# First stage of a hybrid decoder layer re-ordered, with a second buffer for the convolution's product

**Profiler page.** The page is one execution under the profiler, slowest core; times in us unless marked ns, Lnnn a source line. Parts: engine busy times, 40 slices in busy tenths (PEclk is TensorE's granted clock), DMA queues, the critical chain, the costliest instruction groups (busy, mean ns, idle before and its releaser), DMA issues. The chain is left out here.

```text
span 1723.0 us, 28695 instructions; the slowest of 8 cores (1702.0 to 1723.0 us)
## 1 busy us (share of the span) xinstructions
PE 1172.8 (68%) x8126; PEld 650.5 (38%) x8126; DVE 960.3 (56%) x1957; ACT 757.8 (44%) x1547; POOL 296.4 (17%) x382
## 2 busy tenths in 40 slices
PE   2472927668664679677777578678678687455995
PEld 0231503334332345344444345344344444242442
DVE  0139582254765466567466566576576676363554
ACT  0022220233236476466476466475466566240332
POOL 2001121100000131031031121031131122110333
PEclk9676969879777799889889889898989888566998
DMA  9940517844221212201212101111101204803243
GB/s 144 141 61 14 61 25 100 115 74 79 32 49 30 57 16 40 64 15 29 63 17 39 51 15 31 61 27 28 64 16 27 65 3 62 185 2 125 103 161 126
DMA packets 56682, 104.24 MB, mean 60 GB/s; under 512 B 29720, under 2 KB 39384, under 8 KB 51928
## 3 DMA queue, kind: packets, MB, share of 16 engines
q0 software_dynamic: 23872, 58.86, 22.2%
q1 hardware_dynamic: 32664, 43.56, 8.2%
HBM read 139.97 MB, written 21.28 MB: 94 GB/s over the span
## 5 line engine op out<-in xcount | busy, mean ns | idle before, releaser
L400 PE MATMUL ps<-xT,wsl 128*128 128x512 bf16 (+2 forms) x3008 | 656.4, 368 | 92.2 <-DMA xT<-xt 38.5
L400 PEld LDWEIGHTS ps<-xT,wsl 128*128 128x128 bf16 x3008 | 269.9, 106 | 326.6 <-issue 171.4
L535 DVE SCALAR_TENSOR_TENSOR acc<-pre,pv_sb,acc 128x512 f32<-128x512 f32 x240 | 190.9, 795 | 26.6 <-POOL pre L576 10.7
L1552 ACT CAST Qb<-ps 128x512 bf16<-128x512 f32 x192 | 112.0, 583 | 116.9 <-PE ps L1406 115.8
L1083 DVE SCALAR_TENSOR_TENSOR mixT<-ubuf,pvh,mixT 128x1024 f32<-128x1024 f32 x120 | 153.2, 1277 | 0.2
L1746 PE MATMUL ps<-xT,mixT 128*128 128x512 bf16 x576 | 127.2, 385 | 2.4 <-PEq L1202 2.4
L1629 DVE TENSOR_TENSOR Yb<-ps,Yb 128x512 bf16<-128x512 f32 x128 | 87.8, 686 | 61.5 <-PE ps L1424 55.9
L1579 ACT ACTIVATE ubf<-ps,btk 128x128 bf16<-128x128 f32 x136 | 49.9, 367 | 160.8 <-PE ps L1494 160.7
L1665 DVE SCALAR_TENSOR_TENSOR Sb<-Sf,glb,ps 128x128 bf16<-128x128 f32 x120 | 41.1, 343 | 101.0 <-PE ps L1508 81.0
L1548 ACT CAST Pb<-ps 128x512 bf16<-128x512 f32 x160 | 94.9, 593 | 0.2 <-PE ps L1413 0.2
L386 POOL DMA_DIRECT2D wsl<-w x61 | 34.9, 573 | 347.0 <-PE ps L400 263.0
(11 more groups left out here) (280 smaller groups left out, 2017.7 us busy)
## 6 DMA issues: line engine op xcount, KB each, us to landing
wsl<-w POOLq DMA_DIRECT2D x61, 512.0 KB, 6.5
xr<-xown SPq DMA_DIRECT2D x9, 1024.0 KB, 7.7
y<-yo SPq DMA_DIRECT2D x9, 1024.0 KB, 4.7
Ss<-sdelta SPq DMA_DIRECT2D x8, 1024.0 KB, 5.0
odelta_s<-Ss SPq DMA_DIRECT2D x8, 1024.0 KB, 4.0
xT<-w_out POOLq DMA_DIRECT2D x16, 512.0 KB, 12.1
xT<-xt POOLq DMA_DIRECT2D x3, 2048.0 KB, 59.9
kvc<-ck POOLq DMA_DIRECT2D x8, 512.0 KB, 7.1
```

Of the source, the lines that this page charges most:

```text
L400: m = e.matmul(out=ps[bank][:, 0:n], lhsT=wt[:, k, :], rhs=xT[:, k, c0:c0 + n], start=k == 0, stop=k == 15)
L535: e.scalar_tensor_tensor(out=acc[n % 2][:], in0=pre[n % 2][:, t_:t_ + 512], scalar=qw, in1=acc[n % 2][:], op0=ALU.mult, op1=ALU.add).then_inc(
L1552: e.copy(out=Qb[k % 2][:], in_=v3(ps[1][:, 0:512])).then_inc(s_aa.sem, s_aa.up("Q", G, k))
```

**Old kernel.**

| what | value |
|---|---|
| measured time, median of 3 | 1730.79 us (1726.76 to 1731.07) |
| profiled execution, own time | 1724.75 us |
| profiled execution, span of the slowest core | 1723.0 us |
| TensorE matmul busy (PE) | 1172.8 us, 68% |
| TensorE weight load (PEld) | 650.5 us, 38% |
| VectorE (DVE) | 960.3 us, 56% |
| ScalarE (ACT) | 757.8 us, 44% |
| GpSimd (POOL) | 296.4 us, 17% |

**Computes.**

```python
proj = jnp.einsum("bld,de->ble", x, w_in)
# conv group
u = glu_a * jax.nn.sigmoid(glu_b)
hc, conv_state = causal_dwconv(u, conv_prev, conv_w)          # depthwise, 31 taps
hc = layer_norm(hc + conv_b, conv_ln_g, conv_ln_b)
out_conv = jax.nn.silu(hc) * jax.nn.silu(conv_gate)
# deltanet group: short conv (4 taps), SiLU, l2 norm of q and k, gated delta rule
beta = jax.nn.sigmoid(beta_in)
g = -jnp.exp(a_log) * jax.nn.softplus(decay_in + dt_bias)
o, s_final = gated_delta_rule(q, k, v, g, beta, s0)
# memory group: attention into 256 memory tokens
p = jax.nn.softmax(einsum("blhd,bmhd->bhlm", mq, mem_k) * (MEM_HEAD_DIM ** -0.5))
out_mem = einsum("blhm,bmhd->blhd", p, mem_v) * jax.nn.silu(mem_gate)
y = layer_norm(ALPHA * x + concat(out_conv, out_dn, out_mem) @ w_out)
```

**Modification.** It changes the list R1 and what must change with it. A second buffer for the product is laid over a part of `mixT` that the gates of blocks 2 and 3 would fill, and those gates come after the last tap. The taps are placed by estimated costs of the rounds, so that VectorE's and TensorE's work advance together, and the taps of the samples become rounds of their own ("tps"). Memory keys and values and some gates come early, the betas after them; the projections of the first head run beside the attention, as do the later "gl". PSUM rotation is over six banks, and two are kept for "mkv" and "small". The two small copies of the convolution's state go from GpSimd to VectorE. The memory tokens are loaded ahead of the last two parts of x.

```diff
+def weave(main):
+    out, have, tap, tps, us = [], -1, 0, 0, 0
+    pe = dve = 0.0
+    total_pe = sum(pe_us(r) for r in main)
+    total_dve = sum(dve_us(r) for r in main) + 124 * 1.6 + 1.6
+    def one():
+        nonlocal tap, tps, us, dve
+        c, j = divmod(tap, 31)
+        if us == c and j >= 8:
+            out.append(("us", c))
+            us += 1
+        out.append(("tap", c, j))
+        dve += 1.35
+        tap += 1
+        while tps < 31 * c + 31 * (j - 7) // 23:
+            out.append(("tps",) + divmod(tps, 31))
+            tps += 1
+            dve += 0.25
+    for r in main:
+        if r[0] == "gl" and r[2] == 0 and r[1] >= 2:
+            while tap < 31 * (r[1] - 1):
+                one()
+        out.append(r)
+        pe += pe_us(r)
+        dve += dve_us(r)
+        if r[0] == "gl" and r[2] == 2:
+            have = r[1]
+        while tap < 31 * (have + 1) and dve < pe * total_dve / total_pe:
+            one()
+    while tap < 124:
+        one()
     return out
 def phase1_rounds():
...
-        if h == 3:
-            return a
-        m = mem_proj(h + 1)
-        return spread(a[:11], m[:3]) + spread(a[11:], m[3:])
+        return spread(beside, a[:12]) + (spread(tile("mq", h + 1), a[12:]) if h < 3 else a[12:])
...
-    fill = [
-        [("bt", j) for j in range(5)] + [("small",)] + stream(k_chunks(0)) + [("rki", 0)],
-        stream(v_chunks(0) + q_chunks(0)) + [("mkv", j) for j in range(4)],
-        [("mkv", j) for j in range(4, 8)] + [("mkT",)] + mem_proj(0) + att(0) + att(1),
-        att(2),
-    ]
-    out = []
-    for c in range(4):
-        out += gl(c) + (spread(fill[c], taps(c)) if len(fill[c]) > 31 else spread(taps(c), fill[c]))
-    return out + spread(ln(0) + ln(1) + ln(2), att(3))
+    g1 = gl(1)
+    k0 = stream(k_chunks(0))
+    main = gl(0) + mkv(0) + tile("cg", 0) + mkv(1) + tile("mg", 0) + mkv(2) + tile("mg", 1) + mkv(3) + g1[:1] + mkv(4) + g1[1:] 
+    main += mkv(5) + tile("cg", 1)[:1] + mkv(6) + tile("cg", 1)[1:] + mkv(7) + [("mkT",)] + [("bt", j) for j in range(5)] + tile("mq", 0) + [("small",)]
+    main += k0[:12] + [("gT",)] + k0[12:] + [("rki", 0)]
+    main += att(0, stream(v_chunks(0)) + gl(2)) + att(1, tile("mg", 2) + gl(3) + tile("mg", 3)) + att(2, stream(q_chunks(0)))
+    return weave(main) + spread(tile("cg", 2) + tile("cg", 3) + ln(0) + ln(1) + ln(2), att(3, []))
...
-BK1 = banks(R1, 0, 8)
+BK1 = banks(R1, 0, 6)
+BK1.update({("mkv", _a, _m): 6 + _m for _a in range(2) for _m in range(2)})
+BK1.update({("small", _m): 6 + _m for _m in range(2)})
...
             ubuf = sb(ph, "ubuf", [128, 1054])
+            ubufs = [ubuf[:], mixT[:, 2:4, :].rearrange("p a n -> p (a n)").bitcast(F32)[:, 0:1054]]
...  gpsimd
-                for i in (2, 3, 4, 5):
+                for i in (2, 3):
                     x_issue(e, i)
+                e.dma_start(out=mT, in_=memt_d[:, :, :]).then_inc(s_mt.sem, s_mt.up(n=16))
...
-                    if r[0] == "us":
-                        c = r[1]
-                        e.wait_ge(s_cd.sem, s_cd.at("glu", c, 2))
-                        e.wait_ge(s_us.sem, s_us.at(c))
-                        e.tensor_scalar(out=usamp[:, :, 30:38], in0=ev(us2[:]), scalar1=0.5, ...)
-                        e.tensor_scalar(out=cst[:], in0=ubuf[:, 1024:1054], scalar1=0.5, ...)
+                    if r in (("gl", 0, 2), ("cg", 0, 2)):
+                        x_issue(e, 4 + int(r[0] == "cg"))
...  scalar
                     elif r[0] == "cg":
+                        if c in (2, 3):
+                            e.wait_ge(s_cd.sem, s_cd.at("tap", 3, 30))
+                            e.wait_ge(s_cd.sem, s_cd.at("cst", 3))
...
                     elif r[0] == "bt":
+                        if r[1] == 0:
+                            e.wait_ge(s_pj.sem, s_pj.at("mkv", 7))
...  vector
-                        if c and j == 0:
-                            e.wait_ge(s_cg.sem, s_cg.at("cst", c - 1))
-                            e.wait_ge(s_cd.sem, s_cd.at("tap", c - 1, 30))
+                        u = ubufs[c % 2]
+                        if c >= 2 and j == 0:
+                            e.wait_ge(s_cd.sem, s_cd.at("cst", c - 2))
+                            e.wait_ge(s_cd.sem, s_cd.at("tap", c - 2, 30))
...
+                    elif r[0] == "us":
+                        c = r[1]
+                        e.tensor_scalar(out=usamp[:, :, 30:38], in0=ev(us2[:]), scalar1=0.5, ...)
+                        e.tensor_scalar(out=cst[:], in0=ubufs[c % 2][:, 1024:1054], scalar1=0.5, ...)
...
+                            e.scalar_tensor_tensor(out=hc, in0=u[:, j:j + 1024], scalar=cw, in1=hc, op0=ALU.mult, op1=ALU.add)
+                    elif r[0] == "tps":
```

More of the change, by code:

```diff
@@ L96, in spread, with pe_us, dve_us @@
         done = upto
+    return out + extra[done:]
+def pe_us(r):
+    return {"gl": (7.8, 7.8, 2.8)[r[2]] if r[0] == "gl" else 0, "cg": 3.2, "mg": 3.2, "mq": 3.2, "bt": 3.5, "small": 9.0, "mkv": 3.0, "mkT": 0.8,
+            "x": 1.1, "sc": 0.7, "pt": 0.6, "pv": 0.6}.get(r[0], 0.0)
+def dve_us(r):
+    return {"tap": 1.35, "tps": 0.25, "gl": 0.7, "small": 9.0, "tp": 0.85, "sc": 0.9, "pt": 0.9, "pv": 0.4, "ss": 0.3, "us": 0.4}.get(r[0], 0.0)
+def weave(main):
[29 more added lines that the diff above has]
+        one()
     return out
@@ L101, in gl, with tile, mkv, att @@
     def gl(c):
[L102 to L110, removed]
+        return [("gl", c, j) for j in range(3)]
+    def tile(nm, i):
+        return [(nm, i, j) for j in range(3)]
+    def mkv(*js):
+        return [("mkv", j) for j in js]
+    def att(h, beside):
         a = []
@@ L233, in banks @@
             k += 1
[L234 to L237, removed]
         elif r[0] == "lns":
@@ L240, in banks @@
             out["ln2", r[1]] = first + (k + 1) % n
[L241 to L244, removed]
             k += 2
@@ L651, in program @@
             s_kvc = [sig("kvc_dma%d" % i) for i in range(2)]
-            s_kvo = sig("okv_dma")
+            s_kvo = [sig("okv_dma%d" % i) for i in range(2)]
             s_cp, s_ca, s_cd, s_cg = sig("conv_pe"), sig("conv_act"), sig("conv_dve"), sig("conv_pool")
@@ L685, in _ @@
                     head_sync(e, r)
-                    if r[0] == "us":
+                    if r == ("gl", 0, 0):
+                        e.dma_start(out=usamp[:, :, 0:30], in_=sconv[0]).then_inc(s_us.sem, s_us.up(0, n=16))
+                    elif r[0] == "us":
                         c = r[1]
-                        if c == 0:
-                            e.dma_start(out=usamp[:, :, 0:30], in_=sconv[0]).then_inc(s_us.sem, s_us.up(0, n=16))
-                        e.wait_ge(s_cg.sem, s_cg.at("cst", c))
+                        e.wait_ge(s_cd.sem, s_cd.at("cst", c))
                         e.dma_start(out=oconv_p[c], in_=cst[:]).then_inc(s_co.sem, s_co.up("p", c, n=16))
                         e.dma_start(out=oconv_s[c], in_=usamp[:, :, 8:38]).then_inc(s_co.sem, s_co.up("s", c, n=16))
-                    elif r[0] == "tap" and r[2] == 30 and r[1] < 3:
+                    elif r[0] == "tps" and r[2] == 30 and r[1] < 3:
                         c = r[1] + 1
@@ L697, in _ @@
                         e.dma_start(out=usamp[:, :, 0:30], in_=sconv[c]).then_inc(s_us.sem, s_us.up(c, n=16))
-                    elif r == ("mkv", 0):
+                    elif r[0] == "gT":
                         e.wait_ge(s_sa.sem, s_sa.at("gS6"))
@@ L705, in _ @@
                             e.wait_ge(s_ma.sem, s_ma.at("kvst", a, mc))
-                            e.dma_start(out=(omk, omv)[a][128 * mc:128 * mc + 128, :], in_=pf[mc][:]).then_inc(s_kvo.sem, s_kvo.up(a, mc, n=16))
+                            e.dma_start(out=(omk, omv)[a][128 * mc:128 * mc + 128, :], in_=pf[mc][:]).then_inc(s_kvo[mc].sem, s_kvo[mc].up(a, n=16))
                 e.wait_ge(s_co.sem, s_co.at("s", 3))
-                e.wait_ge(s_kvo.sem, s_kvo.at(1, 1))
+                for mc in range(2):
+                    e.wait_ge(s_kvo[mc].sem, s_kvo[mc].at(1))
                 e.wait_ge(s_gcd.sem, s_gcd.at("s"))
@@ L718, in _ @@
                 w_issue(e, 2)
-                for i in (2, 3, 4, 5):
+                for i in (2, 3):
                     x_issue(e, i)
+                e.dma_start(out=mT, in_=memt_d[:, :, :]).then_inc(s_mt.sem, s_mt.up(n=16))
                 e.memset(mqm[:], 0.0).then_inc(s_mg.sem, s_mg.up("zero"))
-                nxt = NW
+                nxt, ended = NW, set()
                 for r in R1:
                     head_pool(e, r)
-                    if r[0] == "us":
-                        c = r[1]
-                        e.wait_ge(s_cd.sem, s_cd.at("glu", c, 2))
-                        e.wait_ge(s_us.sem, s_us.at(c))
[L729 to L735, removed]
+                    if r in (("gl", 0, 2), ("cg", 0, 2)):
+                        x_issue(e, 4 + int(r[0] == "cg"))
+                    elif r[0] == "gT":
+                        kvc_issue(e, 0, 0)
```

(47 more changed lines are left out.)

**Forecast.** No engine alone paced the first stage; TensorE lost time waiting for inputs and weights, sums of squares and pn. Terms -50 - 55 + 3, about -102 us, all on the path, gave 1627 us, between 1592 and 1670 us.

**Outcome.** Slower: a run takes 0.92% more time than it did.

The kernel became a little slower: 1743.97 us (median of 7) against 1730.62 us (median of 7). The ratio is 1.0092, with a 95% interval of 1.0063 to 1.0121. The ratio and its interval compare the fast runs alone; in two runs of the kernel after, the cores of one die showed a lower granted clock and the time was 3 to 4% longer. In the profiled execution the slowest core took 1742.3 us.

What follows compares the result with a forecast made beforehand.

Steps and rivals of the forecast that it cites:

- Step 1: TensorE's waits at the three row-sums of squares, 64.4 us together, thin out as taps run beside any projection; 50 us gained.
- Step 2: Memory attention: of TensorE's 83.0 us waiting for pn, 55 gained, with 20 to 40 projection rounds between steps except last head.
- Step 3: Weight waits: 23.7 us at the beta tile goes, as much again returns at eight short memory tiles loaded during x.
- The two gate tiles in the tail: End of the first stage: two gate tiles fill the tail's own waits, about zero effect.
- The small copies moved to VectorE: First stage: the small copies moved to VectorE cost some 3 us.
- The rival that came true: First stage: taps ahead of every softmax and evacuation step, memory tiles starving another 30 us, near 1740 us; slower 0.04.

**Why the prediction was wrong.**

The forecast was 1627 us (1592 to 1670), with a first stage about 102 us shorter. The stage became 18.2 us longer (start of the second stage, mean of eight cores: 560.8 to 579.0 us), and the kernel 0.92%, about 16 us, slower. That a change of this stage reaches the time nearly in full was right.

**The main cause.** The re-ordering moved TensorE's wait from one consumer of VectorE to another. It removed 53.3 us of waiting at the sums of squares and added 45.5 us of waiting at the softmax product of the memory attention (83.4 to 128.9 us). Two waits of 43.37 and 28.55 us show how. The placing rule lets VectorE's estimated work follow TensorE's, but a block's taps can only be placed once its product exists; the taps that are due and cannot be placed are a debt. The products of convolution blocks 2 and 3 come only inside the attention, at 305 and 391 us, and behind each the rule pays its debt in one row, 27 and 17 taps, ahead of the softmax step that TensorE needs next. With the 18.2 us that TensorE waits longer for weights, the change ends on the slow side.

**Step 1, the sums of squares: right in size.** Of the 64.4 us that TensorE waited at the three row-sums of squares, I counted 50 as gained. Measured: 53.3 us. The reason given was wrong in one point: the taps did not stand in a burst before. The list of the kernel before has no more than two in a row between other rounds; VectorE lagged behind TensorE there and was busy for 49.5 of the 50 us from 200 to 250 us. The changed list has no tap at all among the key projections of the first head, and its rows, of 11, 16, 27 and 17 taps, stand elsewhere.

**Step 2, the softmax: the step that failed.** I said that 55 of the 83 us of waiting on pn, the softmax product, would go because 20 to 40 rounds of projections stand between the steps of a head. The wait grew by 45.5 us, a miss of about 100 us, most of the 120 us by which the stage was missed. Three things were wrong in it.

- The number was misread. In the changed list of rounds, 0 to 5 rounds in which TensorE projects stand between two successive softmax products of a head, 10 to 19 in a whole head, and between those of the last head none.
- The rounds between the steps feed TensorE, but the wait is on VectorE, which runs its rounds in order. I read "taps over the whole stage" as an even spread and did not follow the rule to the places where it could put a tap. A block's taps need the block's product, and two of the four products come in the last half of the stage. The debt that builds up until then could be worked out from the diff.
- The forecast of 28 us lay under the floor. With 56 of the 62 taps of blocks 2 and 3 left out, the wait on pn was still 54.7 us; this is called the floor here. Each step is a chain from TensorE to VectorE, ScalarE, VectorE and back, and on the slowest core of that run 22.8 of 55.0 us fell in the last head, which has little else beside it.

The experiments divide the 128.9 us of waiting on pn. Breaking up the two rows of taps, with all else in place, took it to 103.7 us, the stage became 19.2 us shorter and the time about 25 us. Moving the products of blocks 2 and 3 ahead as well took it to 78.4 us, while 12 us came back at the sums of squares; the profiled stage became 17.4 us shorter still, but the timed runs differ by only 7 us, with intervals that overlap. Leaving 56 taps out of the changed kernel, without either of these, took it to 54.7 us, and the stage became 67.8 us shorter. So the rows account for about a third of the distance to the floor; the rest is VectorE's work that is left for the attention's stretch, and how that divides between its place and its amount stays open. That VectorE's late taps set the pace is shown by leaving them out: 83.6 us less of VectorE's busy time moved the time by about 71 us.

My own first account of the loss, that the two rows were the whole of it, fell too: the two waits behind them were 71.9 us, but breaking the rows up gained about 25 us of time.

**Step 3, the weights: half right.** I counted the 23.7 us of waiting for weights at the betas as gained and the same as lost again at the eight memory tiles. On the mean of the cores the betas went from 21.0 to 9.7 us, the memory tiles from 10.1 to 25.2 us, a wait of the kernel before that I had overlooked, and the other projections, which I had put at nothing, from 2.7 to 17.1 us. Together the waits on weights grew by 18.2 us (33.8 to 52.0). With the last two 2 MB parts of x issued later they were 39.3 us and the time about 14 us lower, so most of this growth is weights that queue behind x, both of which GpSimd issues. It is the memory tiles that gained (25.2 to 12.8 us); the other projections still waited 17.0 us. The page "DMA: Bandwidth & Descriptors" of the Trainium skill, section "Two DMAs through the same engine are not ordered", says that within one queue of one DMA engine descriptors start in order. This run is in line with it: changing the order of issue alone changed the waits.

**The smaller terms.** The two gate tiles in the tail were to fill its waits, at about zero: the waits on pn in the last head went from 28.0 to 23.2 us (slowest cores). The small copies moved to VectorE were put at 3 us; VectorE was busy 7.6 us longer in the stage (277.7 to 285.3, mean of the cores), and no run shows how much of that is the copies or what they cost the time.

**The rival that came true.** The prediction named it as the strongest way to the other side: taps ahead of every softmax step, and memory tiles that starve for weights, ending near 1740 us. It gave a slower kernel less than one chance in twenty. The time was 1744 us. What it had wrong was the shape: not a little at each round, but mainly two long waits behind two rows of taps.

**What stays open.** The second stage, unchanged, was 5.5 us longer in the profile after (1009.7 against 1004.2 us, mean of the cores). It ranged from 1004.2 to 1016.9 us over the six profiles, so the difference is within what the profiles show without a known cause. Of the 5.8 us of other new waits I tested nothing; 4.2 us of them are waits for ScalarE to empty PSUM, which the rotation over six banks in place of eight may have caused.

The page "Perfetto Trace Analysis" of the Trainium skill, section "Optimization Strategy", says that a kernel whose most contended engine changes over time may gain from interleaving those stretches. The runs here agree only in part: the interleaving as it was made lost 0.92%, and with the account of the taps started again at each late product, and these products moved earlier, it gained 0.97% on the kernel before.

**What to carry to other kernels.**

Work that is spread by a budget is spread only where it may be placed: print the order that the rule yields, and count what one engine has queued ahead of each result that another engine waits for. When a wait is removed by moving work, follow the work to its new place and name who waits behind it there; here 53 us left the sums of squares and 46 us turned up at the softmax. Size a gain by the floor of the wait, that is by what would remain if the moved work were not there at all, before counting a share of it as won.

**What the runs showed of the hardware.**

Here a long wait also slowed what followed. In the last 11 us of the 43.37 us wait of the changed kernel TensorE did nothing, and its granted clock was 0.50, the lower of its two levels (1.2 GHz). It was still 0.50 in the first matmuls behind the wait, and 1.00 (2.4 GHz) from 357 to 359 us. The first 16 matmuls of 512 columns behind the wait took 5.56 us, where 16 of the same took 3.62 us 11 us later. The views are windows and then the timeline, slowest core; the columns of a window are its length, the busy time of TensorE, weight load, VectorE, ScalarE and GpSimd, the granted clock, the share of the DMA engines and GB/s:

```profile
300.00:350.00 50.00, 7.75 (x58) 4.65 (x57) 44.27 (x62) 1.50 (x3) 1.06 (x2) 0.61 0.33 26
340.00:351.00 11.00, 0.00 (x0) 0.00 (x0) 10.61 (x19) 0.00 (x0) 0.00 (x0) 0.50 0.00 1
351.40:354.00 2.60, 2.60 (x9) 0.93 (x8) 1.08 (x2) 0.37 (x1) 0.00 (x0) 0.50 0.00 0
357.00:359.00 2.00, 1.93 (x51) 1.87 (x51) 1.71 (x3) 0.88 (x2) 0.25 (x1) 1.00 0.03 8
```

```profile
351.40 5.56 PE L439 MATMUL ps<-xT,wsl 128*128 128x512 bf16 x16
...
362.39 3.62 PE L439 MATMUL ps<-xT,wsl 128*128 128x512 bf16 x16
```

In the first 200 us of the changed kernel a 512 KB weight tile took 14.4 us from issue to landing (median of 19), against 6.9 us over the whole kernel (median of 61). In the same stretch it took 10.1 us before the change (median of 11) and 12.7 us with the two parts of x issued later (median of 20), each on the slowest core.
